# A two-layer diffusion trunk: the order of 64x64 matmuls in two blocks of the RWKV mixer

**Trace summary.** The page is one execution under the profiler, slowest core; times in us unless marked ns, Lnnn a source line. Parts: engine busy times, 40 slices in busy tenths (PEclk is TensorE's granted clock), DMA queues, the critical chain, the costliest instruction groups (busy, mean ns, idle before and its releaser), DMA issues. The chain is left out here.

```text
span 3503.1 us, 68997 instructions
## 1 busy us (share of the span) xinstructions
PE 3325.7 (95%) x28748; PEld 2850.5 (81%) x28748; DVE 1861.5 (53%) x2801; ACT 1165.9 (33%) x1778; POOL 422.5 (12%) x286
## 2 busy tenths in 40 slices
PE   6999999999988899999999999999999978899999
PEld 5888888885667778888888888888885667689897
DVE  4552554665765555544555552554654765555353
ACT  3321222226653233312323321222226643244231
POOL 2000002004313220000011000002004333120000
PEclk9999999999999999999999999999999999999999
DMA  5222221440000012222222222221430000023222
GB/s 208 90 97 72 90 93 56 147 155 37 2 17 4 3 61 90 90 86 83 90 82 69 96 95 67 96 93 46 157 114 31 2 18 3 15 85 96 90 90 95
DMA packets 68277, 263.47 MB, mean 75 GB/s; under 512 B 7552, under 2 KB 8704, under 8 KB 67456
## 3 DMA queue, kind: packets, MB, share of 16 engines
q1 hardware_dynamic: 67664, 256.95, 21.7%
q10 hardware_dynamic: 432, 3.88, 0.3%
HBM read 258.70 MB, written 2.10 MB: 74 GB/s over the span
## 5 line engine op out<-in xcount | busy, mean ns | idle before, releaser
L240 PE MATMUL ps<-hn_hi,w_hi 128*128 128x512 f32 (+1 forms) x3520 | 872.1, 329 | 16.0 <-DVE hn_lo L446 5.9
L240 PE MATMUL ps<-hn_hi,w_lo 128*128 128x512 f32 (+1 forms) x3520 | 873.0, 329 | 0.0
L240 PE MATMUL ps<-hn_lo,w_hi 128*128 128x512 f32 (+1 forms) x3520 | 868.5, 328 | 0.0
L217 ACT ACTIVATE w_hi<-raw 128x1024 fp32r<-128x1024 f32 (+1 forms) x300 | 338.6, 1129 | 1379.6 <-PE ps L240 1225.5
L222 DVE TENSOR_TENSOR w_lo<-raw,w_hi 128x1024 fp32r<-128x1024 f32 (+1 forms) x300 | 396.8, 1323 | 474.9 <-ACT w_hi L217 467.2
L240 PEld LDWEIGHTS ps<-hn_hi,w_hi 128*128 128x128 f32 x3520 | 547.5, 189 | 83.4 <-issue 17.6
L240 PEld LDWEIGHTS ps<-hn_lo,w_hi 128*128 128x128 f32 x3520 | 547.9, 190 | 61.3
L240 PEld LDWEIGHTS ps<-hn_hi,w_lo 128*128 128x128 f32 x3520 | 544.3, 189 | 61.1
L240 PE MATMUL ps<-g_hi,w_hi 128*128 128x512 f32 (+1 forms) x1424 | 397.8, 347 | 6.8 <-DVE g_lo L880 6.8
L240 PE MATMUL ps<-g_lo,w_hi 128*128 128x512 f32 (+1 forms) x1424 | 403.4, 351 | 0.0
L240 PE MATMUL ps<-g_hi,w_lo 128*128 128x512 f32 (+1 forms) x1424 | 397.6, 347 | 0.0
(11 more groups left out here) (276 smaller groups left out, 3991.7 us busy)
## 6 DMA issues: line engine op xcount, KB each, us to landing
raw<-wgu SPq DMA_DIRECT2D x176, 512.0 KB, 3.5
w_mod_one<-wmod SPq DMA_DIRECT2D x109, 512.0 KB, 3.5
raw<-wdn SPq DMA_DIRECT2D x64, 704.0 KB, 4.0
raw<-win SPq DMA_DIRECT2D x44, 512.0 KB, 4.8
w_mod_two<-wmod SPq DMA_DIRECT2D x19, 512.0 KB, 5.7
w_mod_first<-wmod_first SPq DMA_DIRECT2D x4, 2048.0 KB, 22.7
raw<-wout SPq DMA_DIRECT2D x16, 512.0 KB, 3.5
h<-xT ACTq DMA_DIRECT2D x1, 3072.0 KB, 9.7
```

Source lines behind the costliest of these rows:

```text
L217: act.activation(w_hi[s][:, 0:kt, :].rearrange("p k n -> p (k n)"), raw[s][:, 0:kt * P], ACT.Copy).then_inc(hi_ready[s].sem, 1)
L240: mm = pe.matmul(out[:, o:o + b - a], w[:, k, :], m[:, k, a:b], start=(k == 0 and w is w_hi[s] and m is mov_hi), stop=(k == kt - 1 and w i ...
```

**Timings so far.**

- time, median of 3: 3504.92 us (3501.51 to 3509.44)
- time of the profiled execution: 3504.92 us, span 3503.1 us
- PE (matmul) busy: 3325.7 us, 95% of the span, 28748 records
- PEld (weight load) busy: 2850.5 us, 81%
- VectorE (DVE) / ScalarE (ACT) / GpSimd (POOL) busy: 53% / 33% / 12%
- granted TensorE clock, mean: 0.986 of full speed

**Computes.**

```python
def wkv_scan(state0, r, w, k, v, kk, a, reverse):
    '''RWKV-7 state recurrence S <- S diag(w) - (S kk)(kk*a)^T + v k^T, y = S r.
    state0 (B, H, N, N) [value x key]; sequence inputs (B, T, H, N).'''
    ...
    def step(S, inp):
        r_t, w_t, k_t, v_t, kk_t, a_t = inp
        sa = jnp.einsum('bhij,bhj->bhi', S, kk_t)
        S = (S * w_t[:, :, None, :] - sa[..., None] * (kk_t * a_t)[:, :, None, :]
             + v_t[..., None] * k_t[:, :, None, :])
        return S, jnp.einsum('bhij,bhj->bhi', S, r_t)
```

**Change tried.** The order of the matmuls in the two blocks is another; the matmuls, their operands and their outputs are the same. Before, each kind of product of a pair of chunks is issued for the four quarters (row half, column half) in the order (0,0), (1,1), (1,0), (0,1) of the array, then the next kind. After, the loops go by chunk and head, and the three products of one chunk and one head, all in the same quarter, stand behind each other. The score tiles keep their order; there the tuple is only written out.

```diff
-            QUADRANTS = ((0, 0), (1, 1), (0, 1), (1, 0))
...
-                        for tt in range(NTT):
+                        for c in range(NCH):
+                            tt, b = c // 2, c % 2
                             cc = slice(tt * CH, (tt + 1) * CH)
-                            for j, b in QUADRANTS:
-                                pe.matmul(ps[hr(j), 2 + b, cc], neg_w[hr(b), 2 * tt + j, 0:64], b_nat[hr(b), tt, hr(j)],
+                            for j in range(2):
+                                n = 2 * tt + j
+                                pe.matmul(ps[hr(j), 2 + b, cc], neg_w[hr(b), n, 0:64], b_nat[hr(b), tt, hr(j)],
                                           start=True, stop=True)
-                            for j, b in QUADRANTS:
-                                pe.matmul(ps[hr(j), 4 + b, cc], b_nat[hr(b), tt, hr(j)], neg_w[hr(b), 2 * tt + j, 64:128],
+                                pe.matmul(ps[hr(j), 4 + b, cc], b_nat[hr(b), tt, hr(j)], neg_w[hr(b), n, 64:128],
                                           start=True, stop=False)
-                            for j, b in QUADRANTS:
                                 mm = pe.matmul(ps[hr(j), 4 + b, cc], k_nat[hr(b), tt, hr(j)], v_rw[hr(b), tt, hr(j)],
                                                start=False, stop=True)
                         mm.then_inc(chunk_ready.sem, 1)
...
-                        for tt in range(NTT):
+                        for c in range(NCH):
+                            tt, b = c // 2, c % 2
                             cc = slice(tt * CH, (tt + 1) * CH)
-                            for j, b in QUADRANTS:
-                                pe.matmul(ps[hr(j), 6 + b, cc], neg_w[hr(b), 2 * tt + j, 0:64], sc[hr(b), 2 * tt + j, 1, :],
-                                          start=True, stop=True)
-                            for j, b in QUADRANTS:
-                                pe.matmul(ps[hr(j), b, cc], neg_w[hr(b), 2 * tt + j, 64:128], sc[hr(b), 2 * tt + j, 1, :],
-                                          start=True, stop=False)
-                            for j, b in QUADRANTS:
-                                mm = pe.matmul(ps[hr(j), b, cc], v_rw[hr(b), tt, hr(j)], sc[hr(b), 2 * tt + j, 3, :],
-                                               start=False, stop=True)
+                            for j in range(2):
+                                n = 2 * tt + j
+                                pe.matmul(ps[hr(j), 6 + b, cc], neg_w[hr(b), n, 0:64], sc[hr(b), n, 1, :], start=True,
+                                          stop=True)
+                                pe.matmul(ps[hr(j), b, cc], neg_w[hr(b), n, 64:128], sc[hr(b), n, 1, :], start=True,
+                                          stop=False)
+                                mm = pe.matmul(ps[hr(j), b, cc], v_rw[hr(b), tt, hr(j)], sc[hr(b), n, 3, :], start=False,
+                                               stop=True)
                         mm.then_inc(chunk_ready.sem, 1)
```

More of the change, by code:

```diff
@@ L1911, in score_tile @@
                         for i in range(2):
-                            for j, b in QUADRANTS:
+                            for j, b in ((0, 0), (1, 1), (0, 1), (1, 0)):
                                 c = slice(tt * P + b * CH, tt * P + (b + 1) * CH)
```

**Predicted.** TensorE's own pace was taken as the bound: 16 blocks, each 5.4 to 6.5 us longer, add 86 to 104 us; with up to 10.0 us of idle time back, 76 to 104 us. Forecast 3590 us, range 3562 to 3614.

**Outcome.** Run time went up by 0.57%.

The changed kernel takes 3525.38 us (median of 4 runs, 3523.89 to 3528.69) against 3505.27 us before: slower by a factor of 1.0057, 95% interval 1.0043 to 1.0072, or 20 us. At 0.6% the change is less than the 2% from which a time is called slower here; to this outcome, the same, the prediction gave 0.05.

The account below looks back on a forecast made before the run.

Parts of the forecast that it names:

- the pace of one quarter: In the two blocks, one quarter of TensorE's array takes a new record every 60 ns; four quarters in turn give 15 ns.
- the blocks lie on the path: All 86 to 104 us added by the blocks counts: VectorE waits for the second block before forming `r_eff`.
- the idle time given back: In the second block, TensorE's standstill for issue, 10.0 us in eight rounds, should go at the slower pace.
- the gain at a change of quarter: At each of a block's 24 switches of quarter the next record starts about 45 ns early, 1.1 us in all.
- strongest rival: 15 ns is issue pace, or a free quarter passes a blocked one: blocks keep 2.15 us, time 3505 us; same: 0.05.

**Why the prediction was right in direction and wrong in size.**

**The main cause.** The kernel is 20 us slower because six records in a row now go to one quarter of TensorE's array, and each quarter takes a record only every 58 ns. The four quarters no longer work all at once, and each of the 16 blocks of 144 records (two in each of eight rounds) takes 4.10 us instead of 2.15, 31 us in all; 13 us of that are given back by idle time that is no longer there. With only the order within a chunk put back to two records for one quarter and then two for another, and all else as in the changed kernel, the time was 3510.27 us, 1.0004 of the kernel before (0.9995 to 1.0014).

**Right: the pace of one quarter.** The prediction took 60 ns for a record in one quarter from the 15 ns of four quarters in turn and the 30 ns of two. With 36 records in a row for each quarter, a record started every 58.3 ns inside such a run.

**Right: the blocks lie on the path.** VectorE's operation that forms the effective reads `r_eff` waited for the second block in all eight rounds, 24.6 us instead of 20.7, and the span grew by 18.6 us, where the blocks' own growth less the idle time given back comes to 17.8 us (31.2 - 13.4).

**Wrong: the gain at a change of quarter.** The prediction held that a stalled record holds back all behind it, so that at each change of quarter the next run could start about 45 ns early. That step failed. Measured were about 180 ns: the next quarter's run starts while three records of the run before it are still to start. With runs of six this hides half of every run, so that a block grew by 1.95 us and not by the 5.4 to 6.5 us forecast. It is a fixed gain and not a fixed share: with twelve records in a row for a quarter, 700 ns at the pace of one quarter, a run took 520 ns (3565.18 us for the kernel, one run), and with 36 in a row, 2100 ns, it took 1920 ns (3582.67 us, one run). The prediction had named the opposite as its strongest rival, that a free quarter is served past a blocked one, with the time unchanged; that mechanism is there, but it reaches only about three records ahead, so it took off most of the cost and not all of it.

The trace of the kernel before had shown records that overtake, though not how far. After its pause in round one, in the second block (timeline of the kernel before; line 2015 is the block's third product and line 2009 the first product of the next pair of chunks, so in program order all eight records of line 2015 of a group stand ahead of the next records of line 2009):

```profile
1066.64 0.28 PE L2015 MATMUL ps<-sc,v_rw 64*64 64x64 f32 x4 [1.57 <-issue]
1066.70 0.23 PE L2009 MATMUL ps<-sc,neg_w 64*64 64x64 f32 x1
1066.76 0.23 PE L2015 MATMUL ps<-sc,v_rw 64*64 64x64 f32 x3
```

A record of line 2009 starts at 1066.70 us, and three records of line 2015 that stand ahead of it start at 1066.76. The prediction read the first of these rows for the pause alone. It also counted on TensorE working off its instructions in program order, as the description of the kernel says; between quarters the starts do not follow that order.

Two pages of the Trainium skill bear on this. "TensorEngine Tiling (Array Packing)", Tiling Modes, Key Properties, says that tiles operate independently and that different tiles can load weights and multiply in parallel; the trace agrees, down to 15 ns for a record that lasts about 220. "TensorE: Matmul & The Clock Gate", Part 3 (Packing small matmuls), The mechanism, says that matmuls start and end in program order, without reordering. By that rule the prediction's 45 ns would have been right; the starts at 1066.70 and 1066.76 us, and the gain of 180 ns at each change of quarter, contradict it for starts in different quarters. The measurement decides.

**Right in kind, small in size: the idle time given back.** The prediction counted 10.0 us of idle time for issue ahead of two of the second block's lines. With the waits just behind the blocks and one in the first it was 13.4 us, and all of it went. With the new order in the first block alone the kernel took 3511.84 us, 1.0012 of the kernel before (1.0003 to 1.0021): the blocks were slower by 15.6 us (8 x 1.95), and 3.5 us of the idle time was left, so 9.9 us of the cost came back.

**What stays open.** All records here are float32 of 64 columns. Whether the next quarter may run ahead by a number of records, three, or by a span of time, 180 ns, was not told apart; nor do the runs show what in TensorE sets it.

**What to carry to other kernels.**

Small matmuls that go to different quarters of the array should alternate between quarters. One matmul (two records) in a row for a quarter cost nothing here, and the six records of three matmuls nearly doubled the block's time; two matmuls in a row were not measured. To price another order, take the pace of one quarter, multiply by the run's length and subtract the fixed gain at a change of quarter, read from a trace (it held here for runs of 6, 12 and 36 records); and look for records that start out of program order before assuming that TensorE holds them back. A slower stretch of matmuls may also hide idle time for issue behind it, so part of what a faster order would gain is lost again to that wait.

**What the runs showed of the hardware.**

- One quarter of the array took one record of 64 columns in float32 every 58.3 ns, and the next quarter's run started about 180 ns, three records, before the run ahead of it was through. For a record this gave 15 ns with runs of two, 28.5 ns with six, 43 ns with twelve and 53 ns with 36.
- At 15 ns for a record TensorE stopped now and then with no wait that the profile shows. In the sixth round of the kernel before it did so twice (timeline; the number in brackets is the pause):

```profile
2929.70 0.21 PE L2002 MATMUL ps<-v_rw,k_nat 64*64 64x64 f32 x1 [1.34 <-issue]
...
2933.45 0.21 PE L2009 MATMUL ps<-sc,neg_w 64*64 64x64 f32 x1 [1.65 <-issue]
```

Between the two resumptions lie 3.75 us, and by the windows view 128 matmul records and 128 weight loads lie between them (us, busy us and count of PE, PEld, DVE, ACT and POOL, granted clock, DMA share, GB/s):

```profile
2929.69:2933.40 3.71, 2.09 (x128) 1.96 (x128) 0.96 (x1) 0.81 (x1) 0.00 (x0) 1.00 0.02 4
```

That is 29 ns for a record, pauses included, about the pace of the changed kernel, which has none there. The page's queue 8, of kind "instruction", moved 2.33 MB in 142 packets, 16.4 KB each; two of them start between 2924 and 2936 us, at 2927.07 and 2930.82, 3.75 us apart like the resumptions. "Runtime: NRT & Kernel Launch", Instruction fetch mechanics, of the Trainium skill says that instructions are refilled in blocks of 16 KiB, 256 instructions, mostly hidden; the 256 records between two pauses and the size of the packets agree. If these pauses are the wait for that refill, it is not hidden at this pace. That they are is argued from that count, from the packets' times and from the idle time that a slower block hid; no run supplied the instructions in another way.
